# Two input blocks of a seven-product feed-forward pair split earlier, into places of their own, and copied later

**Profile.** How to read it: one execution, slowest core, us unless ns; L and a number is a source line. 1 busy time by engine, 2 the same in 40 slices (tenths; PEclk the granted TensorE clock), 3 DMA queues, 4 the chain that set the end, 5 groups by cost and what they waited for, 6 DMA issues and landing times.

```text
span 2147.7 us, 43008 instructions
## 1 busy us (share of the span) xinstructions
PE 2108.6 (98%) x17095; PEld 2080.3 (97%) x17095; DVE 1302.9 (61%) x1995; ACT 941.8 (44%) x1727; POOL 860.1 (40%) x708
## 2 busy tenths in 40 slices
PE   8999999999999999999999999999999999999998
PEld 8999999999989999999999999999999899999998
DVE  5988700587367888840189885007863788888202
ACT  5445433442344554543354454334424454544333
POOL 3433344443315433344544334453432345333442
PEclk9999999999999999999999999999999999999999
DMA  5234442322234233442423345332222343344422
GB/s 152 81 110 127 148 140 85 92 79 72 67 97 138 70 89 116 131 158 85 118 61 89 110 126 169 115 109 66 80 69 60 97 138 89 89 120 123 157 87 75
DMA packets 389341, 224.54 MB, mean 105 GB/s; under 512 B 9780, under 2 KB 380264, under 8 KB 387880
## 3 DMA queue, kind: packets, MB, share of 16 engines
q1 hardware_dynamic: 372208, 213.19, 33.9%
q10 hardware_dynamic: 16952, 8.81, 1.4%
HBM read 200.41 MB, written 21.56 MB: 103 GB/s over the span
## 4 chain that ended last, share of the span: by engine, by line
PE 88%; DVE 7%; issue 3%; ACT 2%; POOL 1%; DMA 0%; DVEq 0%; SPq 0%; POOLq 0%; ACTq 0%
PE ps L715 54%; PE ps L772 28%; PE ps L947 1%; DVE x L1994 1%; DVE xb L1797 1%; DVE y L1988 1%; POOL w_lo L636 1%; DVE xs_lo L1748 1%; DVE w_lo L1852 0%; PE ps L1109 0%; PE ps L1126 0%; PE ps L1021 0%; DMA x_tok<-in_x_prompt_dram 0%; ACT o_hi L1627 0%; PE ps L1048 0%
## 5 line engine op out<-in xcount | busy, mean ns | idle before, releaser
L636 POOL TENSOR_TENSOR w_lo<-raw,w_hi 128x384 fp32r<-128x384 f32 (+1 forms) x452 | 558.1, 1244 | 677.3 <-ACT w_hi L1315 677.2
L1315 ACT ACTIVATE w_hi<-raw 128x384 fp32r<-128x384 f32 (+1 forms) x452 | 246.9, 559 | 455.9 <-PE ps L715 451.8
L772 PE MATMUL ps<-xb,w_hi 128*128 128x272 f32 x2048 | 388.3, 288 | 4.7 <-DVE w_lo L1852 4.4
L715 PE MATMUL ps<-xs_hi,w_hi 128*128 128x288 f32 (+1 forms) x1568 | 345.2, 292 | 5.0 <-DVE xs_lo L1748 4.2
L715 PE MATMUL ps<-xs_hi,w_lo 128*128 128x288 f32 (+1 forms) x1568 | 340.1, 288 | 0.0
L715 PE MATMUL ps<-xs_lo,w_hi 128*128 128x288 f32 (+1 forms) x1568 | 339.5, 288 | 0.0
L772 PEld LDWEIGHTS ps<-xb,w_hi 128*128 128x128 f32 x2048 | 321.4, 188 | 7.1 <-DVE w_lo L1852 3.7
L772 PE MATMUL ps<-xb,w_lo 128*128 128x272 f32 x1024 | 295.3, 288 | 0.0
L715 PEld LDWEIGHTS ps<-xs_hi,w_hi 128*128 128x128 f32 x1568 | 257.2, 188 | 12.2 <-DVE xs_lo L1748 6.2
L715 PE MATMUL ps<-h_hi,w_lo 128*128 128x256 f32 x1272 | 267.2, 289 | 0.0
L715 PE MATMUL ps<-h_lo,w_hi 128*128 128x256 f32 x1272 | 266.1, 288 | 0.0
(11 more groups left out here) (264 smaller groups left out, 3761.8 us busy)
## 6 DMA issues: line engine op xcount, KB each, us to landing
raw<-in_w_gu_dram SPq DMA_DIRECT2D x176, 512.0 KB, 4.2
raw<-in_w_in_dram SPq DMA_DIRECT2D x56, 512.0 KB, 3.8
raw<-in_w_down_dram SPq DMA_DIRECT2D x64, 384.0 KB, 3.4
raw<-in_w_down_dram SPq DMA_DIRECT2D x64, 320.0 KB, 3.1
h_away<-low_away SPq DMA_DIRECT2D x44, 272.0 KB, 4.5
h_lo<-h_away SPq DMA_DIRECT2D x8, 1088.0 KB, 7.5
raw<-in_w_out_dram SPq DMA_DIRECT2D x16, 512.0 KB, 3.9
ret_state<-in_state_ret_dram SPq DMA_DIRECT2D x8, 512.0 KB, 6.6
```

The source lines that it names most:

```text
L636: pool.tensor_tensor(lo, raw[:, u, k0:k0 + n, :], hi.bitcast(F32), ALU.subtract)\
L715: mm = pe.matmul(bank_part(bank, a), w, v[:, k, TOK[a]], start=(start and n == 0), stop=(stop and n == 2))
L772: mm = pe.matmul(ps[:, j, 0:TH], w[j][:, k, :], xb[:, c_, part, k, :], start=(k == 0 and m == 0), stop=(k == KH - 1 and m == 2))
L1315: act.activation(hi, raw[:, u, k0:k0 + n, :], ACT.Copy).then_inc(hi_split, 1)
```

**Starting point.**

- time, median of 3 runs: 2149.25 us (2149.09 to 2149.68)
- profiled execution, its own time: 2149.47 us
- span of that execution: 2147.7 us
- TensorE busy (matmul): 2108.6 us, 98%
- VectorE busy: 1302.9 us, 61%
- ScalarE busy: 941.8 us, 44%
- GpSimd busy: 860.1 us, 40%
- chain that ended last: TensorE 88%, VectorE 7%, issue 3%, ScalarE 2%
- line 715, plain, down and projection products: 54% of that chain
- line 772, the seven products of the pairs: 28% of that chain

**Task.**

```python
def rmsnorm(x, g):
    y = x * lax.rsqrt(jnp.mean(x * x, axis=-1, keepdims=True) + EPS)
    return y * g

def swiglu(x, w_gu, w_down):
    gate, up = jnp.split(x @ w_gu, 2, axis=-1)
    return (jax.nn.silu(gate) * up) @ w_down

for l in range(2):        # 512 + 32 tokens, D_MODEL = 1024, D_FF = 2816
    n = norm_g[l]
    x = x + 0.5 * rmsnorm(swiglu(rmsnorm(x, n[0]), w1_gu[l], w1_down[l]), n[1])
    x = x + rmsnorm(mixer(rmsnorm(x, n[2]), ...), n[3])
    x = x + 0.5 * rmsnorm(swiglu(rmsnorm(x, n[4]), w2_gu[l], w2_down[l]), n[5])
```

**Modification.** Blocks 0 and 1 (the inputs of products 3 and 4) are split during the plain tiles, into places of their own in the arrays of the hidden values (`first_t1`, `first_t3_hi`, `first_t3_lo`). Pairs 0 and 1 read them there. During pair 1 ScalarE copies both parts of both blocks into `xb` (`move_t1`, `move_t3`), where pair 2 and all later ones read them. In the first pair's window ScalarE starts with the split of term 3 in place of the high part of block 0. In `up` the split of block 4 comes ahead of the rounding of tile 2, the weight roundings come ahead of blocks 6, 0 and 1, and VectorE's normed inputs, low parts and input sums are spread between the steps of the plain tiles.

```diff
+        _, first_t1 = overlay(("ahead_of_first_t1", [P, (KF + 17) * T], F32), ("first_t1", [P, 2, KH, TH], F32R))
+        _, first_t3_hi = overlay(("ahead_of_first_t3", [P, (KF - 2) * T], F32), ("first_t3_hi", [P, KH, TH], F32R))
+        _, first_t3_lo = overlay(("ahead_of_first_t3_lo", [P, (KF + 7) * T], F32), ("first_t3_lo", [P, KH, TH], F32R))
...
+        def xb_part(c_, part, n):
+
+            if c_ == 0 and n < 2:
+                return first_t1[:, part]
+            if c_ == 1 and n < 2:
+                return (first_t3_hi, first_t3_lo)[part][:, :, :]
+            return xb[:, c_, part]
...
# TensorE, pair_terms
+                    if n == 2 and c_ == 0:
+                        pe.wait_ge(t1_moved.sem, t1_moved.at(l, f))
+                    if n == 2 and c_ == 1:
+                        pe.wait_ge(t3_moved.sem, t3_moved.at(l, 2 * f + 1))
...
-                            mm = pe.matmul(ps[:, j, 0:TH], w[j][:, k, :], xb[:, c_, part, k, :],
+                            mm = pe.matmul(ps[:, j, 0:TH], w[j][:, k, :], xb_part(c_, part, n)[:, k, :],
...
# ScalarE, xb_split
-                    if c_ != 6:
+                    if c_ in (2, 3):
                         act.wait_ge(split_used[SPLIT_SLOTS - 1], 2 * plain_end(l, f) + 1)
-                act.activation(xb[:, c_, 0], xb_source(c_), ACT.Copy).then_inc(xb_high.sem, 1)
+                act.activation(xb_part(c_, 0, 0), xb_source(c_), ACT.Copy).then_inc(xb_high.sem, 1)
+
+            def move_t1(l, f):
+
+                act.wait_ge(xb_ready.sem, xb_ready.at(l, f * NTERM + 3))
+                act.activation(xb[:, 0], first_t1[:, :, :, :], ACT.Copy).then_inc(t1_moved.sem, 1)
+
+            def move_t3(l, f):
+
+                act.wait_ge(xb_ready.sem, xb_ready.at(l, f * NTERM + 4))
+                for part in range(2):
+                    act.activation(xb[:, 1, part], xb_part(1, part, 0), ACT.Copy).then_inc(t3_moved.sem, 1)
...
# ScalarE, pair_window
                     keep(l, f, n)
+                    if n == 1:
+                        move_t1(l, f)
                 else:
-                    xb_split(l, f, 0)
                     term_split(l, f, 0, 3)
                     keep(l, f, n)
-                    xb_split(l, f, 1)
                     plain_tile(l, f, TILE0 - 1)
                     xb_split(l, f, 2)
                     plain_high(l, f, TILE0 - 1)
                     xb_split(l, f, 3)
                 if more:
                     for j in range(6):
+                        if n == 1 and j == 2:
+                            move_t3(l, f)
                         term_split(l, f, n + 1, j)
...
# ScalarE, up
                     plain_tile(l, f, t)
+                    if t == 2:
+                        xb_split(l, f, 4)
                     plain_high(l, f, t)
                     if t == 2:
-                        xb_split(l, f, 4)
                         xb_split(l, f, 5)
-                    elif t == 3:
-                        xb_split(l, f, 6)
                     if t < TILE0 - 2:
                         for u in ((1,) if t == 0 else (2 * (t % 2), 2 * (t % 2) + 1)):
                             split_high(g + t // 2 + 1, u, FULL_KT)
+                    if t == 2:
+                        xb_split(l, f, 6)
+                        xb_split(l, f, 0)
+                    elif t == 3:
+                        xb_split(l, f, 1)
...
# VectorE, pair_window
                     plain_scale(l, f, TILE0 - 1)
-                    xb_low(l, f, 3)
                     term_low(l, f, 0, 3)
-                    xb_low(l, f, 4)
+                    xb_low(l, f, 5)
                     plain_product(l, f, TILE0 - 1)
-                    xb_low(l, f, 5)
                     term_sum(l, f, 1, 1)
                     xb_low(l, f, 6)
                     plain_low(l, f, TILE0 - 1)
...
# VectorE, up
-                behind = {1: lambda: norm_inputs(l, f),
-                          2: lambda: (xb_low(l, f, 0), xb_low(l, f, 1), input_sum(l, f, 1), input_sum(l, f, 2)),
-                          3: lambda: (xb_low(l, f, 2), input_sum(l, f, 3), input_sum(l, f, 4))}
-                for t in range(TILE0 - 1):
-                    plain_scale(l, f, t)
-                    plain_product(l, f, t)
-                    plain_low(l, f, t)
-                    if t in behind:
-                        behind[t]()
+                plain_scale(l, f, 0)
+                norm_inputs(l, f, 0)
+                plain_product(l, f, 0)
...
+                norm_inputs(l, f, 4, 5, 6, 7)
+                plain_scale(l, f, 2)
+                plain_product(l, f, 2)
+                xb_low(l, f, 0)
+                plain_low(l, f, 2)
+                xb_low(l, f, 1)
+                input_sum(l, f, 1)
+                input_sum(l, f, 2)
+                plain_scale(l, f, 3)
+                xb_low(l, f, 2)
+                plain_product(l, f, 3)
+                input_sum(l, f, 3)
+                plain_low(l, f, 3)
+                xb_low(l, f, 3)
+                input_sum(l, f, 4)
+                plain_scale(l, f, 4)
+                xb_low(l, f, 4)
+                plain_product(l, f, 4)
+                plain_low(l, f, 4)
```

More of the change, by code:

```diff
@@ L338, in trunk_kernel @@
         outer_ready, inner_ready = sig("outer_ready", 2 * (3 * NPAIR - 1)), sig("inner_ready", 2 * (4 * NPAIR + 1))
+        t1_moved, t3_moved = sig("t1_moved", 2), sig("t3_moved", 2 * 2)
         kept_ready, c_ready = sig("kept_ready", 2 * NPAIR), sig("c_ready", 2 * NPAIR * len(C_ORDER))
@@ L1782, in plain_low, with norm_inputs @@
                 wait(dve, h_ready, l, f * KF + t)
-            def norm_inputs(l, f):
-                for k in range(KD):
+            def norm_inputs(l, f, *ks):
+                for k in ks:
                     half = slice(2 * (k // KH), 2 * (k // KH) + 2)
@@ L1796, in xb_low @@
                 wait(dve, xb_high, l, f * NTERM + i)
-                dve.tensor_tensor(xb[:, c_, 1], xb_source(c_), xb[:, c_, 0].bitcast(F32), ALU.subtract)\
+                dve.tensor_tensor(xb_part(c_, 1, 0), xb_source(c_), xb_part(c_, 0, 0).bitcast(F32), ALU.subtract)\
                    .then_inc(xb_ready.sem, 1)
@@ L1944, in up @@
             def up(l, f):
-                behind = {1: lambda: norm_inputs(l, f),
-                          2: lambda: (xb_low(l, f, 0), xb_low(l, f, 1), input_sum(l, f, 1), input_sum(l, f, 2)),
-                          3: lambda: (xb_low(l, f, 2), input_sum(l, f, 3), input_sum(l, f, 4))}
-                for t in range(TILE0 - 1):
-                    plain_scale(l, f, t)
-                    plain_product(l, f, t)
-                    plain_low(l, f, t)
-                    if t in behind:
-                        behind[t]()
+                plain_scale(l, f, 0)
+                norm_inputs(l, f, 0)
+                plain_product(l, f, 0)
+                norm_inputs(l, f, 1)
+                plain_low(l, f, 0)
+                plain_scale(l, f, 1)
+                norm_inputs(l, f, 2)
+                plain_product(l, f, 1)
+                norm_inputs(l, f, 3)
+                plain_low(l, f, 1)
+                norm_inputs(l, f, 4, 5, 6, 7)
[17 more added lines that the diff above has]
+                plain_low(l, f, 4)
                 for i in SUM_ORDER[0]:
```

**Outcome.** New time over old: 1.0025, so close to no change.

| | before | after |
|---|---|---|
| time, median of 11 runs | 2149.54 us (2148.75 to 2149.75) | 2154.68 us (2154.06 to 2155.39) |
| span of the profiled execution | 2147.7 us | 2153.5 us |

The kernel became slower by 5.1 us. The ratio is 1.0025, with a 95% interval of 1.0016 to 1.0034.

The account below looks back on a forecast made before the run. TensorE was taken to bound the kernel; VectorE's 0.45 us plus the third split's 1.2 us, about 1.6 us in each of four blocks, made 6.5 us slower: 2155.5 us, between 2145.5 and 2159.5.

Parts of the forecast that it names:

- The copies come to 4.0 us: ScalarE, between second pair's save and third pair's third split: four 1.0 us copies exceed 2.72 us idle, delaying it 1.2 to 1.3.
- VectorE's saving of 2.4 us: First pair's window: two 1.2 us subtractions removed become idle time behind ScalarE's high copies; VectorE's chain ends 0.45 us later.
- The work moved into the plain tiles finds room: Plain tiles: the work moved there was claimed to fit, adding nothing to the forecast sum.
- Nothing here can give more than about 6.8 us: TensorE's stops at the pair handovers, 4.4 us for VectorE and 2.4 us behind GpSimd, cap any gain at 0.3%.
- The strongest way to the other side: ScalarE keeps ahead, VectorE's chain shortens 2.4 us, waits vanish but for copies' 1.2 us: about 2144.5 us; faster by over 0.2%: 0.15.

**Why the prediction was right, and which terms were off.**

The time rose from 2149.54 to 2154.68 us, and 2155.5 us was forecast. The main cause of the loss is the copies of blocks 0 and 1: in each feed-forward block they put 3.9 us of ScalarE work in front of a step that had only 2.72 us of idle time ahead of it. That step is the third split of the third pair, and TensorE's first product of that pair waits for it. With the copies left out (later pairs then read blocks 2 and 3 in place of 0 and 1) the changed kernel took 2150.40 us, and with the copies alone added the kernel before, which took 2149.71 us beside these runs, took 2153.60 us: 4.3 us less and 3.9 us more, of the 5.1 us. That the change brought no gain to set against it has another cause, told under the second point.

All runs can be put on one scale: the time from the start of the last scaling of the plain tiles to the first product of the third pair, in the first block. The column before the last is four times the difference, less what the plain tiles gave back in those kernels that have the change's order there (0.7 us, see below); the last is the measured time against the kernel before. "High copies ahead" is the kernel after with ScalarE's two remaining high copies of the first pair's window (blocks 2 and 3) each made ahead of the step that kept it waiting.

| kernel | from, to | us | against before | times 4, less 0.7 | measured |
|---|---|---|---|---|---|
| before | 93.27, 115.74 | 22.47 | | | |
| after | 92.85, 116.78 | 23.93 | +1.46 | +5.1 | +5.1 |
| after, no copies | 92.22, 115.06 | 22.84 | +0.37 | +0.8 | +0.7 |
| before, with copies | 92.97, 116.53 | 23.56 | +1.09 | +4.4 (nothing taken off) | +3.9 |
| after, high copies ahead | 92.38, 113.52 | 21.14 | -1.33 | -6.0 | -6.7 |
| the same, no copies | 92.89, 113.11 | 20.22 | -2.25 | -9.7 | -10.1 |

In the kernel after, the four blocks lose 1.46, 1.46, 1.45 and 1.44 us by this measure, so the factor of four is fair.

Point by point:

- The copies come to 4.0 us, do not fit into 2.72 us, and delay the third split by 1.2 to 1.3 us. The mechanism held, and the size was 1.09 us (23.93 - 22.84). TensorE's stop ahead of the third pair's first product grew from 0.39 to 1.46 us. From start to start the copies took 1.91 + 1.00 + 1.00 us on ScalarE, and there was 0.1 us more room than listed: the idle time counts from the listed end of the step before, while a step of ScalarE that waits for nothing starts about 0.1 us ahead of that end (112.28, where the copy from 110.37 is listed with 2.02 us). The Trainium skill, page "VectorE: DVE Perf Modes", section "The TRN2 errata — SBUF-src ops pay a fixed extra latency per instruction", gives ScalarE, from SBUF to SBUF and without a faster mode, 224 cycles plus one for each element at 1.2 GHz; by estimate that makes 1.09 us for 1088 elements and 2.00 us for 2176, and the trace agrees, with 1.10 and 2.02 us.
- VectorE's saving of 2.4 us in the first pair's window (two of four subtractions) turns into idle time, because it waits for ScalarE's two remaining high copies, and its chain gets 0.45 us later. It turned into 2.60 us of idle time, and the chain got 0.37 us later. Counted from the start of the last scaling, the first subtraction came after 2.79 us where 2.83 had been forecast, and the last after 6.45 where 6.53 had been, so this term was right step by step and not by luck. With nothing changed but the place of these two copies in ScalarE's order, the changed kernel took 2142.99 us in place of 2154.68. What VectorE needs besides these copies was there, for with them ahead neither subtraction waited; ScalarE was held by the steps ahead of the copies, which waited for TensorE's first product and VectorE's multiplication. The prediction had the saving of that product wait for VectorE's last scaling; by the trace the product came last, but only by 0.1 us (the saving starts at 93.66, the scaling ends at 93.56). While VectorE waits 1.48 us for a copy, it starts nothing of what stands behind: the multiplication starts at 96.85, right after the subtraction, though the SiLU that it reads had ended at 94.60. The Trainium skill, page "PSUM — Partial Sum Buffer", section "Engine vs sequencer instructions", calls the queues of ScalarE and VectorE "strict FIFO"; this trace agrees, with that multiplication.
- The work moved into the plain tiles finds room. It did, and a little more. From the first scaling of the first plain tile to the first scaling of the last, the four blocks took 50.79, 50.45, 50.44 and 50.42 us before, and 50.31, 50.36, 50.37 and 50.36 us after: 0.7 us given back. In the first block 0.24 us of this is a wait of TensorE for GpSimd's low weights, which is gone; ScalarE's weight roundings there come at 61.12 us and after, where three of them had come at 65.19. What gave back the rest is not shown. The prediction had put this term at nothing. Its sum, 0.45 and 1.2 us in four blocks, is 6.6 us before it rounds it to 6.5 (and the time down to 2155.5, where 2149.25 + 6.5 is 2155.75), and that is 1.5 us over the 5.1 us measured: 0.7 for this term, 0.4 for the copies and 0.3 for VectorE's chain. These misses all point the same way, so none of them hid another.
- Nothing here can give more than about 6.8 us. This was wrong. It summed the waits of TensorE at the pairs that the profile lists. With the high copies ahead and the copies of blocks 0 and 1 left out none of these waits is left, and the kernel took 2139.63 us, 10.1 us under the kernel before: 6.8 us, 0.7 us of the plain tiles, and some 2.6 us that no wait had listed, most of which the last section finds.
- The strongest way to the other side: VectorE's chain does get 2.4 us shorter, because ScalarE keeps ahead of it; then the waits vanish but for the copies' 1.2 us, and the kernel takes about 2144.5 us. It did not come about in the change as it was made; with ScalarE's two high copies ahead the kernel took 2142.99 us. The 2144.5 does not follow from the waits that it names: 6.8 us less, with 1.2 us left in each of four blocks, is 2147.2 us. It fits only 2.4 us less the copies' 1.2 us, in four blocks.

**What to carry to other kernels.**

Work taken off the engine that holds the critical chain is worth something only if what its remaining steps wait for also comes earlier: follow each remaining step back to the engine that feeds it, in that engine's order, and look for a step there that waits in turn. In this kernel copies between other steps of an engine cost what exceeded the idle time ahead of the next step that another engine waited for, and this can be read from the trace before the change is built: 3.9 us into 2.72 us, read from start to start. When a relocation pays nothing, try the order of the feeding engine first; here moving two instructions turned 5.1 us of loss into 6.7 us of gain.

**What the runs showed that had not been expected.**

In these kernels a stop of TensorE cost more than the idle time listed for it. In the first feed-forward block of the kernel before TensorE stops three times between the first pair and the third, listed with 0.62, 0.60 and 0.39 us. Around the second of these stops:

```profile
112.45 0.42 PE L772 MATMUL ps<-xb,late_hi 128*128 128x272 f32 x2
112.70 0.29 PE L772 MATMUL ps<-xb,late_lo 128*128 128x272 f32 x1
113.59 0.52 PE L772 MATMUL ps<-xb,last_hi 128*128 128x272 f32 x2 [0.60 <-POOL late_lo L670]
113.94 0.28 PE L772 MATMUL ps<-xb,late_lo 128*128 128x272 f32 x1
```

A matmul is listed with 0.29 us but the next one starts 0.125 us after it when nothing holds (112.45 to 112.70 for two), so 0.16 us of the last one before the stop is counted as busy in which a next one could have started. From 112.70 to 113.59 are 0.89 us where 0.125 us were due, 0.76 us lost; and from 113.59 to 113.94 the first two matmuls take 0.35 us in place of 0.25. The listed waits of the block add up to 1.61 us before the change, while the kernel that has none of them (ScalarE's two high copies ahead, the copies of blocks 0 and 1 left out) is 2.25 us shorter over the same stretch, 20.22 us in place of 22.47: 0.21 us more for each stop. Here TensorE's listed waits were a lower bound of what could be won.
